# Layer norms without their weights in a two-layer decoder kernel, and values projected tile by tile

### Which function is being tuned?

```python
def layer_norm(x, g, b):
    mu = xf.mean(-1, keepdims=True)
    var = jnp.mean(jnp.square(xf - mu), -1, keepdims=True)
    return (xf - mu) * lax.rsqrt(var + LN_EPS) * g + b

for layer in range(DEPTH):
    sh_a, sc_a, g_a, sh_f, sc_f, g_f = jnp.split(cond @ ada_w[layer] + ada_b[layer], 6, axis=-1)
    h = modulate(x, sh_a, sc_a)                       # x * (1 + scale) + shift
    if layer < N_A_LAYERS:
        mix = nsa_mixer(h, ...)
    else:
        kv = (x @ shared_w_kv)                        # keys, values from x, not from h
        mix = swa_sink_mixer(h, w_q, k_sh, v_sh, sinks, w_out, rel_bias)
    x = layer_norm(ALPHA * x + (1.0 + g_a) * mix, ln_g[layer, 0], ln_b[layer, 0])
    h = modulate(x, sh_f, sc_f)
    ffn = grouped_moe(h, router_w, router_b, w_gate, w_up, w_down)
    x = layer_norm(ALPHA * x + (1.0 + g_f) * ffn, ln_g[layer, 1], ln_b[layer, 1])
```

### What was edited?

The norms n = 0, 1, 2 (all but the last) now write only (x - mean) times the reciprocal root, in one pass. The weights and biases of norms 0 and 2 are folded on VectorE into the conditioning's shift and scale columns; those of norm 1 are applied as columns when the turned tile leaves PSUM. The rows of X itself, which the residual needs, get weight and bias later: in the expert tiles 2 to 9 of the same layer (norms 0 and 2), and before attention 1 (norm 1). So `tokens` in DRAM hold the normalized rows without weights. VectorE does both sums of the answers, GpSimd none, and each tile's pass stands behind the sums of the next tile; the two answers of a tile come in one transfer of 1 MB. The shared values are projected tile by tile between the turns, ahead of the keys. In `output(0)` rows 3 and 4 are reduced ahead of the tiles, and the loads of experts 1 to 3 are issued earlier. In both output stages the last tile is turned ahead of the router's third tile.

```diff
...
@@ -187,7 +189,7 @@
         factor = small[:, 40:56].rearrange("p (i h) -> p i h", i=NT)
         mins_of = mins[:, 0, :].rearrange("p (s a) -> p s a", a=2)
         sums_of = sums[:, 0, :].rearrange("p (s a) -> p s a", a=2)
-        lng, lnb = XT[:, 0:D], XT[:, D:2 * D]
+        ln_rows = [(XT[:, 0:D], XT[:, D:2 * D]), (G[:, 0, 0, :], G[:, 0, 1, :])]
         Xg = WORK[:, 0:2 * D].rearrange("p (b n) -> p b n", b=2)
         XgT = HT[:, 0:4, :].rearrange("p a n -> p (a n)").rearrange("p (b k s) -> p b k s", b=2, k=KD)
         hmidT = HT[:, 4, :].rearrange("p (b m s) -> p b m s", b=2, m=2)
@@ -201,7 +203,7 @@
         Y = WORK[:, 2 * D:4 * D].rearrange("p (b n) -> p b n", b=2)
         silu = WORK[:, 5120:5632].rearrange("p (b n) -> p b n", b=2)
         hmid = WORK[:, 5632:6144].rearrange("p (b n) -> p b n", b=2)
-        Y1 = HT[:, :, :].rearrange("p k t -> p (k t)").rearrange("p (i n) -> p i n", i=NT)
+        later_answers = HT[:, :, :].rearrange("p k t -> p (k t)").rearrange("p (i n) -> p i n", i=NT)
         onehot = O[:, :, :].rearrange("p i n -> p (i n)").bitcast(F16).rearrange("p (e i s) -> p e i s", e=N_EXP, i=NT)
         places = O[:, :, :].rearrange("p i n -> p (i n)").bitcast(F16)[:, 0:NT * N_EXP * CAP].rearrange(
             "p (i s) -> p i s", i=NT)
@@ -256,14 +258,17 @@
         plan("row2", "D", [6])
         for layer in range(2):
             if layer == 1:
-                for i in range(NT):
-                    plan(f"xT1.{i}", "AD")
-                plan("kv", "ADADAD")
+                plan("xT1.0", "AA")
+                for i in range(1, NT):
+                    plan(f"xT1.{i}", "AA" if i < NT - 1 else "AD")
+                    plan(f"vT1.{i - 1}", "A")
+                plan(f"vT1.{NT - 1}", "A")
+                plan("kv", "AD")
+            else:
+                plan("row3", "D", [5])
+                plan("row4", "D", [6])
             for i in range(NT):
                 plan(f"wo{layer}.{i}", "DD")
-                if layer == 0 and i == NT - 1:
-                    plan("row3", "D", [5])
-                    plan("row4", "D", [6])
                 if i:
                     plan(f"hf{layer}.{i - 1}", "AD")
             plan(f"hf{layer}.{NT - 1}", "AD")
...
...
@@ -410,6 +415,9 @@
         WS = [[3, 1, 2, 0], [3, 1, 2, 0]]
         stored = sem("stored")
         hT1_ready = sem("hT1_ready")
+
+        def answers_of(i):
+            return (O if i < 2 else later_answers)[:, i % 2 * 2:i % 2 * 2 + 2, :]
 
         def expert_slot(layer, n):
             s = WS[layer][n % SLOTS]
@@ -606,8 +614,9 @@
 
             def norm_params(n):
                 layer, sub = n // 2, n % 2
-                sp.dma_start(lng, t["ln_g"][layer, sub:sub + 1, :].to_broadcast([P, D])).then_inc(ln_in, 16)
-                sp.dma_start(lnb, t["ln_b"][layer, sub:sub + 1, :].to_broadcast([P, D])).then_inc(ln_in, 16)
+                lng, lnb = ln_rows[sub]
+                sp.dma_start(lng, t["ln_g"][layer, sub:sub + 1, :].to_broadcast([P, D])).then_inc(ln_in[sub], 16)
+                sp.dma_start(lnb, t["ln_b"][layer, sub:sub + 1, :].to_broadcast([P, D])).then_inc(ln_in[sub], 16)
 
             def expert_load(layer, dst, e, done):
                 for j, w in enumerate(("moe_w_gate", "moe_w_up")):
@@ -657,8 +666,7 @@
                     sp.wait_ge(scattered[layer][b], 16 * TILES // 2)
                 src = answers[layer].rearrange("(i p r) n -> p i r n", p=P, r=2)
                 for i in range(NT):
-                    sp.dma_start(O[:, i, :], src[:, i, 0, :]).then_inc(answers_in[i], 16)
-                    sp.dma_start(Y1[:, i, :], src[:, i, 1, :]).then_inc(answers_in[i], 16)
+                    sp.dma_start(answers_of(i), src[:, i, :, :]).then_inc(answers_in[i], 16)
 
             def general(layer):
                 sp.wait_ge(M["down"], TILES * (layer + 1))
@@ -673,30 +681,31 @@
                 down_load(layer, n)
 
 
-            norm_params(0)
             first_expert(0, 0)
-            for i in range(NT):
-                sp.wait_ge(ln_done, 0 * NT + i + 1)
-                sp.dma_start(tokens[0][i * P:(i + 1) * P, :], X[:, i, :]).then_inc(tokens_out[0], 16)
             sp.wait_ge(product, stage["row3"][-1] + 1)
             first_expert(0, 1)
-            sp.wait_ge(product, stage["row4"][-1] + 1)
-            for n in (2, 3):
-                first_expert(0, n)
+            norm_params(0)
             wait_evacuated(sp, "row4")
             for c in (3, 4):
                 sp.dma_start(ada_rows[c:c + 1, :].rearrange("o (j n) -> (o j) n", j=4), rows_of(c)[0:P:32, :]).then_inc(rows_later, 16)
+            for i in range(NT):
+                if i == NT - 1:
+                    sp.wait_ge(product, stage[f"wo0.{i}"][-1] + 1)
+                    first_expert(0, 2)
+                sp.wait_ge(ln_done, 0 * NT + i + 1)
+                sp.dma_start(tokens[0][i * P:(i + 1) * P, :], X[:, i, :]).then_inc(tokens_out[0], 16)
+            first_expert(0, 3)
             sp.wait_ge(rows_out, 48)
             sp.wait_ge(rows_later, 32)
             for r, c, o in ((0, 2, 0), (1, 2, D), (2, 3, D), (3, 4, 0)):
                 sp.dma_start(adaC[:, 1, r, :], ada_rows[c, o:o + D].rearrange("(p k) -> p k", p=P)).then_inc(cols_in[1], 16)
             gate_rows(1)
-            norm_params(1)
             expert_loads(0)
             general(0)
             answers_back(0)
             load("wkv", slot("wkv")[:, 0:KD * 512].rearrange("p (k n) -> p k n", k=KD),
                  t["shared_w_kv"].rearrange("(p k) n -> p k n", p=P))
+            norm_params(1)
             attention_loads(1)
             matrix("wo1.0", t["swa_w_out"][0][:, 0:512], None)
             matrix("wo1.1", t["swa_w_out"][0][:, 512:1024], [(product, stage["kv"][-1] + 1)])
@@ -774,6 +783,9 @@
 
             wait_item(pool, "kcvc")
             toeplitz_rows(scratch_back, bias_back, T, 640, toeplitz)
+            for n in range(3):
+                for c, w in enumerate(("ln_g", "ln_b")):
+                    pool.dma_start(lncol[:, n, c, :], t[w][n // 2, n % 2].rearrange("(p k) -> p k", p=P)).then_inc(lncol_in, 16)
 
             def scale(layer):
@@ -793,10 +805,6 @@
             def norm(n):
 
                 for i in range(NT):
-                    if n % 2 and i + 1 < NT:
-                        pool.wait_ge(answers_in[i + 1], 32 * (n // 2 + 1))
-                        nc.gpsimd.tensor_tensor(O[:, i + 1, :], O[:, i + 1, :], Y1[:, i + 1, :], ALU.add)\
-                            .then_inc(answers_sum, 1)
                     pool.wait_ge(ln_var, NT * n + i + 1)
                     nc.gpsimd.tensor_tensor(mv[:, i, 2:3], mv[:, i, 1:2], nhalf[:, :], ALU.pow).then_inc(ln_rstd, 1)
@@ -1173,6 +1181,9 @@
                         return ring[:, s, 4096 + k * 512:4096 + (k + 1) * 512]
                     return as_matrix(f"wo{layer}.{b}")[:, k, :]
 
+                if layer == 0:
+                    reduce_rows(3)
+                    reduce_rows(4)
                 for name in ("wo0.1a", "wo0.1b") if layer == 0 else ("wo1.0", "wo1.1"):
                     wait_item(pe, name)
                 for i in range(NT):
@@ -1181,14 +1192,12 @@
                         for k in range(KD):
                             last = mm(bank(j)[:, :], OT[:, k, i * P:(i + 1) * P], weights(b, k), k == 0, k == KD - 1)
                         last.then_inc(product, 1)
-                    if layer == 0 and i == NT - 1:
-                        reduce_rows(3)
-                        reduce_rows(4)
                     if i:
                         normed(i - 1)
-                for i in range(NT - 1):
+                for i in range(NT - 2):
                     router(i)
                 normed(NT - 1)
+                router(NT - 2)
                 router(NT - 1).then_inc(product, 1)
 
             def find_slots(layer):
@@ -1322,14 +1331,25 @@
             output(0)
             find_slots(0)
             experts(0)
+
+            def shared_values(i):
+                j, = stage[f"vT1.{i}"]
+                wait_bank(pe, j)
+                wait_evacuated(pe, f"xT1.{i}")
+                for k in range(KD):
+                    last = mm(bank(j)[:, 0:KVW], XTk[:, k, i * P:(i + 1) * P], as_matrix("wkv")[:, k, KVW:2 * KVW],
+                              k == 0, k == KD - 1)
+                last.then_inc(product, 1)
+
             for i in range(NT):
                 pe.wait_ge(ln_done, NT + i + 1)
                 turn_tile(f"xT1.{i}", i, spread(0))
-            for i in range(NT):
-                wait_evacuated(pe, f"xT1.{i}")
-            wait_item(pe, "wkv")
-            by_columns(stage["kv"][0:2], as_matrix("wkv"), (0, P), XTk)
-            by_tokens(stage["kv"][2:], as_matrix("wkv"), KVW, KVW, XTk)
+                if i == 1:
+                    wait_item(pe, "wkv")
+                if i:
+                    shared_values(i - 1)
+            shared_values(NT - 1)
+            by_columns(stage["kv"], as_matrix("wkv"), (0, P), XTk)
```

(96 more changed lines are left out.)

### Where does the old version spend its time?

How to read it: one execution, slowest core, us unless ns; L and a number is a source line. 1 busy time by engine, 2 the same in 40 slices (tenths; PEclk the granted TensorE clock), 3 DMA queues, 4 the chain that set the end, 5 groups by cost and what they waited for, 6 DMA issues and landing times.

```text
span 1147.1 us, 16171 instructions
## 1 busy us (share of the span) xinstructions
PE 955.5 (83%) x6229; PEld 486.2 (42%) x6229; DVE 506.9 (44%) x1286; ACT 275.8 (24%) x782; POOL 248.1 (22%) x315
## 2 busy tenths in 40 slices
PE   5999997999898899649999815999989928999930
PEld 2546763555555544513333213645544523333310
DVE  1235724666668535552223265134445572222227
ACT  0222213454545501102112101044430112112100
POOL 4000101242335401111211131044541110121113
PEclk9899998989999999659999956999999958999975
DMA  8999953246521050747999380012153353899742
GB/s 325 404 355 329 372 206 110 93 147 238 164 95 56 2 202 37 300 157 266 376 400 414 118 316 4 0 49 64 60 221 142 129 214 118 336 416 400 299 152 102
DMA packets 66702, 234.80 MB, mean 205 GB/s; under 512 B 7895, under 2 KB 22319, under 8 KB 53147
## 3 DMA queue, kind: packets, MB, share of 16 engines
q1 hardware_dynamic: 57692, 210.29, 48.4%
q0 software_dynamic: 8928, 23.41, 5.5%
HBM read 223.07 MB, written 25.27 MB: 216 GB/s over the span
## 4 chain that ended last, share of the span: by engine, by line
PE 78%; DVE 9%; issue 5%; DMA 4%; POOL 2%; ACT 2%; SPq 0%; POOLq 0%; DVEq 0%; ACTq 0%
PE ps L888 69%; PE ps L1084 4%; PE ps L1214 2%; DMA ring<-in_ada_w 2%; POOL mv L801 1%; DMA HT<-answers 1%; DVE WORK L1683 1%; PE ps L1151 1%; DVE O L1835 1%; PE ps L1250 1%; DMA WORK<-tokens,slot_rows 1%; DVE stats L1925 1%; ACT WORK L1453 1%; DMA answers<-WORK,slot_rows 1%; DVE X L1921 1%
## 5 line engine op out<-in xcount | busy, mean ns | idle before, releaser
L888 PE MATMUL ps<-ring,HT 128*32 128x512 f32 (+2 forms) x1856 | 292.2, 584 | 5.2 <-ACT HT L1493 2.8
L888 PE MATMUL ps<-HT,ring 128*128 128x512 f32 x320 | 152.8, 614 | 5.5 <-ACT G L1441 3.1
L888 PEld LDWEIGHTS ps<-ring,HT 128*32 128x32 f32 (+1 forms) x1856 | 93.0, 116 | 111.5 <-issue 102.7
L1453 ACT ACTIVATE WORK<-WORK,mins 128x128 f32<-128x128 f32 (+5 forms) x192 | 101.2, 528 | 134.7 <-DVE mins L1683 134.7
L888 PE MATMUL ps<-ring,O 128*128 128x512 f32 (+1 forms) x288 | 118.9, 572 | 1.4 <-ACT O L1478 1.4
L788 POOL TENSOR_SCALAR WORK<-WORK,small,GT 128x128 f32<-128x128 f32 (+3 forms) x128 | 83.8, 665 | 152.0 <-DVE small L1691 151.8
L888 PE MATMUL ps<-KTV,HT 128*32 128x512 f32 x576 | 90.9, 624 | 3.7 <-ACT HT L1493 3.7
L888 PEld LDWEIGHTS ps<-HT,ring 128*128 128x128 f32 x320 | 57.1, 191 | 77.6 <-issue 74.5
L1084 PE MATMUL ps<-ident,WORK 128*128 128x128 f32 x432 | 67.2, 284 | 21.1 <-ACT G L1465 15.1
L1889 DVE TENSOR_TENSOR WORK<-WORK,ps 128x256 f32<-128x256 f32 x24 | 10.1, 421 | 165.9 <-ACT WORK L1510 165.9
L888 PEld LDWEIGHTS ps<-ring,O 128*128 128x128 f32 x288 | 55.9, 206 | 60.2 <-issue 57.4
(11 more groups left out here) (220 smaller groups left out, 1067.0 us busy)
## 6 DMA issues: line engine op xcount, KB each, us to landing
ring<-in_ada_w SPq DMA_DIRECT2D x80, 512.0 KB, 5.6
ring<-in_moe_w_gate SPq DMA_DIRECT2D x24, 1024.0 KB, 10.3
ring<-in_moe_w_up SPq DMA_DIRECT2D x24, 1024.0 KB, 12.6
ring<-in_moe_w_down SPq DMA_DIRECT2D x24, 1024.0 KB, 10.0
KTV<-in_moe_w_gate SPq DMA_DIRECT2D x8, 1024.0 KB, 9.2
KTV<-in_moe_w_up SPq DMA_DIRECT2D x8, 1024.0 KB, 11.8
KTV<-in_moe_w_down SPq DMA_DIRECT2D x8, 1024.0 KB, 12.2
ring<-in_ada_w SPq DMA_DIRECT2D x2, 3072.0 KB, 20.4
```

The source lines that it names most:

```text
L888: return nc.tensor.matmul(out, lhsT, rhs, start=start, stop=stop)
L1453: last = nc.scalar.activation(p, p, ACT.Exp, scale=-1.0, bias=mins_of[:, u % 4, a:a + 1], accum_out=sums_of[:, u % 4, a:a + 1])
```

### How fast was the old version?

| what | before |
|---|---|
| median of 3 runs (lowest to highest) | 1148.97 us (1146.78 to 1150.76) |
| the profiled execution's own time | 1148.84 us |
| its span | 1147.1 us |
| TensorE busy | 955.5 us (83%) |
| VectorE busy | 506.9 us (44%) |
| ScalarE busy | 275.8 us (24%) |
| GpSimd busy | 248.1 us (22%) |
| chain that ended last, TensorE's share | 78% |
| attention 0 ends, output stage 0 runs | 403 to 479 us |
| experts 0, to the last answers written | 504 to 663 us |
| answers read, norm, turns, keys and values | 663 to 734 us |
| queries and attention 1, output stage 1 | 735 to 925 us |
| experts 1, last norm, store | 949 to 1147 us |

### Did it help?

New time over old: 0.9757, so faster.

The changed kernel took 1121.26 us (median of 4 runs, 1115.21 to 1125.51), the kernel before 1147.88 beside it; the ratio is 0.9757, with a 95% interval of 0.9727 to 0.9788. It is faster by 2.4%. The profiled execution took 1121.49 us, its span is 1119.8.

What follows compares the result with a forecast made beforehand. Mostly TensorE work, but VectorE sets the pace between layer 0's experts and layer 1's attention and after the last experts. Gains 15.5 + 5 + 3 + 1 + 2.3 = 27 us, 2 held back: 1124 us, range 1116 to 1132.

Steps and rivals of the forecast that it cites:

- 2 were held back: Of the 27 us of summed gains, 2 us were not counted, as a reserve for clock and contention.
- Between the layers, 15.5 us: Layer 0's experts to layer 1's attention: shorter VectorE tiles, values inside that stretch; queries start near 719 instead of 734.8.
- The keys' late evacuation, priced at 2.8 us: Before layer 1's queries: moving the keys out of PSUM now comes last and costs 2.8 us.
- GpSimd's additions: VectorE's second pass takes 3.29 us while GpSimd adds beside it, 1.28 us where it runs alone.
- Output stages, 5 us in layer 1 and 3 us in layer 0: End of each output stage: fourth turn ahead of the third router, which fills a wait; 5 us and 3 us gained.
- row sums (1.4 us): Layer 0's output stage: row sums taken off VectorE's path gain 1.4 us.
- 1.9 us of row reduction: Layer 0's output stage: row reduction now ahead of TensorE's product costs 1.9 us.
- First gather, 1 us: Layer 0: expert weights loaded earlier, out of the first gather's way, gain 1 us.
- Last norm, 2.3 us: The last norm keeps both passes but loses GpSimd's adds: 2.3 us gained.
- The feared side: Restoring passes, early weight loads and late key evacuation delay expert tiles and queries, TensorE at half clock through values: 1155 us.

### Why was the prediction right, and where it was off?

The forecast was 1124 us, by a sum of 27 us of which 2 were held back; 1121.26 were measured, and the traces show 27.3 us less. The main cause of the gain is VectorE's shorter chain between the two layers, from the first sum of answers to the last token tile ready: 30.0 us before, 20.9 after, where the whole stretch up to the end of the first query pair of layer 1 fell by 15.1. With the value projection put back behind the keys and this chain kept short, 10.5 of the 15.1 us stayed. With the norms' two passes put back alone, the chain took 27.8 us and the queries of layer 1 started 4.6 us later. So the mechanism was right. That the total came so close is in part luck: the terms below were off by up to 3 us each, in both directions, and the same instructions ahead of the change took up to 8 us more or less from one profile to the next. Step by step:

- *Between the layers, 15.5 us.* Measured 15.1: the stretch from the first sum to the end of the first query pair fell from 80.3 to 65.1 us. It has three parts. VectorE's chain fell by 9.1 us, where 8 were forecast. A tile took 5.0 us, forecast 5.1; but four tiles at 5.1 would end 20.4 us behind the first sum, and the forecast put 22.0 without saying why. The two passes put back alone gave 6.9 of the 9.1 us back, GpSimd's additions put back alone 2.0; no run put both back. The tile-wise values gave 4.6 us: with them alone put back behind the keys the stretch took 69.8 us. The 1.4 us left over are the way from the last tile to what follows it: with the values behind the keys, as before, the keys start 3.8 us behind the last tile instead of 5.5. Beside this stands that ScalarE now empties each turned tile at once, where it waited for the fourth norm before; no run isolated that. (Two readings of the forecast were a little off: its own times, 734.8 less 719, give 15.8 and not 15.5, and the tiles of the kernel before finished 8.0, 6.0 and 6.0 us apart, not 6.1.)
- *The keys' late evacuation, priced at 2.8 us.* Since the keys are now projected last, TensorE has to wait until VectorE has copied them out of PSUM. This step failed in its size: it priced the wait alone. TensorE waited 3.1 us, its granted clock fell from 1.00 to 0.50, and the first query pair took 17.0 instead of 14.0 us. With one value tile put behind the keys, the wait was 0.5 us, the pair took 13.97 us, and the stretch lost 5.8 us. The true price was twice the forecast one. The total hid this, because the keys ended 2.5 us sooner behind the first sum than forecast (45.0 us, forecast 47.5), and 2 us had been held back for the clock.
- *GpSimd's additions.* The forecast took the 3.29 us of VectorE's pass, 1.28 where nothing ran beside it, for the price of an addition running beside it. With the additions put back alone, the passes beside them took 2.7 us instead of 0.81 between the layers, and 3.24 instead of 1.28 or 1.30 in the last norm. So GpSimd's help cost more than it saved: the last tile came 2.0 us later, though three sums were off VectorE.
- *Output stages, 5 us in layer 1 and 3 us in layer 0.* Measured 4.1 and 4.5. With the old router order alone put back, the way from the last product to the router's sigmoid took 3.5 (layer 0) and 2.5 us (layer 1) longer: 16.1 us in both. The forecast expected the third router to fill a wait, and it does; the last two routers stayed at the lower clock all the same (0.50, 6.85 us for both in layer 1). The rest is put down to the shorter pass, which had no term of its own here, and in layer 0 to the row sums (1.4 us) less 1.9 us of row reduction ahead of the products. With the two passes put back alone this way took 1.8 (layer 0) and 0.8 us (layer 1) longer; in layer 1 profiles with the same instructions differ by up to 1.9 us, so that its share stays open. For layer 0 the forecast's terms were "the same" 5 us, plus 1.4, less 1.9: that is 4.5, what was measured, and not the 3 that went into its sum.
- *First gather, 1 us.* The way from the sigmoid to the first turn of the experts fell from 25.5 to 24.3 us in layer 0; in layer 1, where nothing changed there, it stayed at 24.3. No run put the later weight loads back.
- *Last norm, 2.3 us.* The last pass ended 1.9 us sooner behind the first sum (27.8 us, before 29.6), and with GpSimd's additions put back alone 1.5 of these were lost again; the store behind it took 0.5 us more, which leaves 1.4. This term was over-sized, by more than half of what it brought.
- *Not forecast.* The experts of layer 0 took 1.3 us less, those of layer 1 1.7 less. The first is 1.0 us below the kernel before in every profile with the change (162.0 to 163.2 us, before 164.2); the second isn't clear of noise, as profiles with the same instructions took 186.5 to 188.4 us there, before 188.4. From the last answers' landing in DRAM to the first sum it took 4.9 us instead of 5.4, in layer 1 4.8 instead of 5.8; there each tile's answers now come in one transfer. No run isolated this. Against it stand 1.3 us more in attention 1, where the granted clock was 0.90 instead of 1.00 over its last 16 us. They aren't the change's either: two of the runs with one edit, with the same instructions there, took 101.5 us like the kernel before.
- *The feared side.* The forecast's way to end slower was that the passes which restore the rows of X delay the experts and the queries, and that TensorE stays at the lower clock through the values. The restoring passes cost 1.22 us each, and no stretch of the experts grew; the eight passes ahead of attention 1 ended at 720.2 us while the first query pair ran to 727.4. Of the values only the first tile ran in part at the lower clock (4.7 us, the next ones 3.6).

### What carries over to other kernels?

Between two TensorE stages, count what the slowest engine does per tile and take out or defer whatever the next stage doesn't need in that form; a weight per channel can be applied where channels lie on partitions, and the rows be restored where the engine idles. When work is reordered for TensorE, ask what it then waits for last, and price the wait together with the lower clock behind it; a small independent product behind the last big one paid twice here (2.7 us of wait and 3.0 of clock). An addition given to GpSimd wasn't free for VectorE when both read large tiles at the time: 1.9 us for a pass that met one. And before a gain of 1 or 2 us in a stretch is given a cause, look how far profiles with the same instructions there lie apart: 0.4 us in one stretch here, 1.9 in another.

### What did the runs show of the hardware?

- VectorE normalized a tile of 128x1024 float32 in 0.81 us as `tensor_scalar`, and took 1.28 us as `scalar_tensor_tensor`, whose second operand is a tensor. The Trainium skill, "VectorE: DVE Perf Modes", section "Mode 2×_2P", says that an operation with a single tensor source in SBUF streams its two halves through two read ports, which a second tensor would occupy; the trace agrees (0.81 against 1.28 us).
- Beside GpSimd's addition of two tiles, both forms of the pass were held up to about its end (2.71 and 2.75 us for the first; 3.24 and 3.29 us for the second), while the statistics, which ran beside it in the kernel before from 671.04 us, took their usual 1.42 us for two. The Trainium skill, "SBUF — State Buffer", section "SBUF: two separate sides", describes the port pair shared by the two engines as an exclusive lock held for a whole instruction; the trace agrees (with GpSimd's sums put back, both passes beside an addition between the layers ended 0.55 us behind the addition's end, 677.23 behind 676.68 and 683.41 behind 682.86). GpSimd's addition stretched too, from 2.33 to 3.00 us, when VectorE's sum had started 0.4 us ahead of it.
- Where TensorE idled for 3.1 us behind the keys, the query pair took 17.0 us in the changed kernel, 16.9 with the old router order, 15.7 with two passes and 15.4 with GpSimd's sums, against 13.97 behind a wait of 0.5 us: the same wait cost between 1.5 and 3.0 us of clock.
- The clock also fell without an idle time. In output stage 1 of the changed kernel two routers (128x16 products) took 4.36 us at a granted clock of 0.81, and the turn and the two routers that followed them at once ran at 0.50 (6.85 us for the two routers); in layer 0 the first two routers ran at 1.00, the turn behind them at 0.73 and the next two at 0.50. With the values put back behind the keys, the same first two routers of layer 1 took 3.64 us.
- Attention 1 took 101.5 us in three profiles, with a granted clock of 1.00 over its last 15 us, and 102.7 or 102.8 in four others, with 0.90 over its last 16 us.
- Profiles of kernels with the same instructions up to the end of attention 0 reached the first output product up to 8 us apart (403.3 to 411.4 us). Two of them differed by 6.3 us there (405.1 and 411.4), and 5 of these lay in the first 53 us.
